# Dilated and forgetting mixers: splits dealt by need, evacuations in TensorE's order, rows turned at a step's end

### What does this kernel compute?

```python
def mixer_b(h, mem_n, w_mem_kv, cos, sin, w_in, w_out):
    q, k, v, q_mem = split(h @ w_in)                 # 1024 x 2560
    q, k = apply_rope(q), apply_rope(k)              # 12 heads of 64
    for g, (window, dilation) in enumerate(((128, 1), (512, 4), (2048, 16))):
        o, l = dilated_window_attention(q[g], k[g], v[g], window, dilation)   # 4 heads each
    merged = sum(softmax(lses) * outs)               # 256 wide
    y = concatenate([merged, memory_attention(q_mem, mem_n, w_mem_kv)])       # 4 more heads
    return y @ w_out                                 # 512 x 1024

def mixer_c(h, mem_n, w_mem_kv, w_in, forget_bias, w_out):
    q, k, v, f_logit, q_mem = split(h @ w_in)        # 1024 x 2572
    log_f = log_sigmoid(f_logit + forget_bias)
    att = forgetting_attention(q, k, v, log_f)       # scores + cumsum(log_f) differences, causal
    y = concatenate([att, memory_attention(q_mem, mem_n, w_mem_kv)])
    return y @ w_out                                 # 1024 x 1024
```

### Which lines change?

`DEAL` names for each group of blocks the row tiles it covers, and moves some output blocks: in the dilated mixer, block 0 of the upper tile comes at step 19 and block 1 of the upper tile after the last turn. `split_limits` says for each step how far units are split: as far as TensorE touches them two steps later, instead of two units a step. VectorE evacuates the first two chunks in the order t0 chunk 0, t0 chunk 1, t1 chunk 0, t1 chunk 1, with at most two splits between, and signals chunk 0 before them. The turning of rows moves from the middle of a step to its end, on all three engines, and one step number down.

```diff
--- before.py
+++ after.py
@@ -339,40 +339,46 @@
             "mix_c": [[(0, GRP), (MIX, GRP)], [(3 * MIX, HEADS1 + MEMW)], [(GRP, GRP), (MIX + GRP, GRP)],
                       [(2 * MIX, HALF)], [(2 * GRP, GRP), (MIX + 2 * GRP, GRP)], [(2 * MIX + HALF, GRP)]],
         }
+        BOTH, LOWER, UPPER = range(TT), range(1), range(1, TT)
         DEAL = {
-            "mix_b": [("in", 2, 0, 4), ("in", 3, 5, 6), ("in", 4, 7, 10), ("in", 5, 11, 14), ("out", 0, 15, 16),
-                      ("out", 1, 17, 18)],
-            "mix_c": [("in", 2, 0, 3), ("in", 3, 4, 6), ("in", 4, 7, 10), ("in", 5, 11, 13), ("out", 0, 13, 14),
-                      ("out", 1, 15, 15), ("out", 2, 16, 17), ("out", 3, 18, 18)],
+            "mix_b": [("in", 2, BOTH, 0, 4), ("in", 3, BOTH, 5, 6), ("in", 4, BOTH, 7, 10), ("in", 5, BOTH, 11, 14),
+                      ("out", 0, LOWER, 16, 16), ("out", 1, LOWER, 18, 18), ("out", 0, UPPER, 19, 19)],
+            "mix_c": [("in", 2, BOTH, 0, 3), ("in", 3, BOTH, 4, 6), ("in", 4, BOTH, 7, 10), ("in", 5, BOTH, 11, 14),
+                      ("out", 0, BOTH, 14, 15), ("out", 1, BOTH, 15, 16), ("out", 2, BOTH, 16, 17),
+                      ("out", 3, BOTH, 18, 18), ("out", 4, LOWER, 19, 19), ("out", 5, LOWER, 19, 19)],
         }
         OUT_ORDER = {"mix_b": [2, 3, 0, 1], "mix_c": [6, 7, 0, 1, 2, 3, 4, 5]}
-        OUT_AHEAD = {"mix_b": 2, "mix_c": 6}
-        TURN_AT = {"mix_b": {13: 1, 20: 0}, "mix_c": {9: 3, 13: 0, 17: 1, 20: 2}}
+        TURN_AT = {"mix_b": {12: 1, 20: 0}, "mix_c": {8: 3, 12: 0, 16: 1, 20: 2}}
         PLACED = {"mix_b": {1: 8}, "mix_c": {3: 4, 0: 8, 1: 12, 2: 16}}
 
         def quanta(kind):
 
             cut = [[] for _ in range(max(TURN_AT[kind]))]
-            early = 0
-            for what, d, first, last in DEAL[kind]:
-                cells = [(what, d, t, u) for t in range(TT) for u in range(CHUNK_UNITS if what == "in" else 1)]
+            for what, d, ts, first, last in DEAL[kind]:
+                cells = [(what, d, t, u) for t in ts for u in range(CHUNK_UNITS if what == "in" else 1)]
                 for i, cell in enumerate(cells):
                     cut[first + i * (last - first + 1) // len(cells)].append(cell)
-                early += what == "out"
-            cut[-1] += [("out", k, 0, 0) for k in range(early, OUT_AHEAD[kind])]
-            rest = [("out", k, 0, 0) for k in range(max(early, OUT_AHEAD[kind]), OUT_K[kind])]
-            return cut, rest + [("out", k, TT - 1, 0) for k in range(early, OUT_K[kind])]
+            dealt = {cell for part in cut for cell in part}
+            rest = [("out", k, t, 0) for t in range(TT) for k in range(OUT_K[kind])]
+            return cut, [cell for cell in rest if cell not in dealt]
 
         def early_out(kind):
-            return sum(what == "out" for what, *_ in DEAL[kind])
-
-        def used_by(kind):
+            return sum(what == "out" and TT - 1 in ts for what, _, ts, *_ in DEAL[kind])
+
+        def units_by(kind, t):
 
             got, n_ = [], 2 * CHUNK_UNITS
             for part in quanta(kind)[0]:
-                n_ += sum(q[2] == TT - 1 for q in part)
+                n_ += sum(q[2] == t for q in part)
                 got.append(n_)
             return got
+
+        def split_limits(kind):
+
+            touched, used = units_by(kind, 0), units_by(kind, TT - 1)
+            last = len(used) - 1
+            return [min(touched[min(s + 2, last)], (used[s - 1] if s else 2 * CHUNK_UNITS) + RING) if s < last - 2
+                    else used[s - 1] + RING for s in range(last + 1)]
 
         MIXERS = ("mix_a", "mix_b", "mix_c", "nsa", "stick", "conv", "moba")
         WIDTH = {"mix_a": A_IN, "mix_b": B_IN, "mix_c": C_IN, "nsa": NSA_IN, "stick": 3 * D,
@@ -1019,7 +1025,6 @@
                         turned_p.append(turn_p(heads, step - 3, base))
                     if kind == "mix_c" and step == 2:
                         running_sums()
-                    turn_y(step)
                     if 0 <= step - 1 < n_heads:
                         score(heads, step - 1, base, turned_qk)
                     if 0 <= step - 4 < n_heads:
@@ -1028,6 +1033,7 @@
                                 pe.wait_ge(g_taken[t], g + heads[step - 4]["v_taken"])
                         weigh(heads, step - 4, base, turned_p)
                     dense(cut[step])
+                    turn_y(step)
                 turn_y(n_heads + 4)
                 dense(rest)
                 c["att"] = base + n_heads
@@ -1415,10 +1421,8 @@
 
                 normed()
                 n, heads, nch = c["unit"], plan(kind), len(widths_of(kind))
-                base, n_heads, used = c["att"], len(heads), used_by(kind)
-                ahead(n + RING)
-                for d in range(2):
-                    ahead(n + (d + 1) * CHUNK_UNITS + RING)
+                base, n_heads, limits = c["att"], len(heads), split_limits(kind)
+                ahead(n + RING + 2)
                 if "lead" in hooks:
                     hooks["lead"]()
                 for step in range(n_heads + 5):
@@ -1428,18 +1432,18 @@
                         copy_p(heads[step - 3], step - 3)
                     if (step, "sums") in hooks:
                         hooks[step, "sums"]()
+                    if 0 <= step - 1 < n_heads:
+                        exps(heads[step - 1], step - 1, base)
+                    if step < n_heads + 4:
+                        ahead(n + limits[step])
+                    if (step, "shares") in hooks:
+                        hooks[step, "shares"]()
                     grp = TURN_AT[kind].get(step)
                     if grp is not None:
                         bank = t_read(c["T"])
                         fn(hid_hi[:, 2 * grp:2 * grp + 2, :], bank[:, :].rearrange("p (k s) -> p k s", k=2), ACT.Copy)\
                             .then_inc(turn_hi, 1)
                         c.up("T")
-                    if 0 <= step - 1 < n_heads:
-                        exps(heads[step - 1], step - 1, base)
-                    if step < n_heads + 4:
-                        ahead(min(c["split"] + 2, n + (used[step - 1] if step else 2 * CHUNK_UNITS) + RING))
-                    if (step, "shares") in hooks:
-                        hooks[step, "shares"]()
                 c["att"] = base + n_heads
                 c["unit"] = n + nch * CHUNK_UNITS + OUT_K[kind]
                 c.up("chunk", nch)
@@ -1959,12 +1963,16 @@
                         dve.wait_ge(unit_used, n + (d + 1) * CHUNK_UNITS)
                     evac(d, t)
 
-                for d in range(2):
-                    for t in range(TT):
-                        take(d, t)
-                    ahead(n + (d + 1) * CHUNK_UNITS + RING)
-                    if ("chunk", d) in hooks:
-                        hooks["chunk", d]()
+                take(0, 0)
+                take(1, 0)
+                take(0, 1)
+                if ("chunk", 0) in hooks:
+                    hooks["chunk", 0]()
+                ahead(n + RING + 1)
+                take(1, 1)
+                ahead(n + RING + 2)
+                if ("chunk", 1) in hooks:
+                    hooks["chunk", 1]()
 
                 def finished(part):
                     for what, d, t, u in part:
@@ -1981,19 +1989,19 @@
                         c.up("T")
                     if kind == "mix_c" and step == 2:
                         c.up("T")
+                    if 0 <= step - 4 < n_heads:
+                        place(heads[step - 4], step - 4, base)
+                    if step < n_heads + 4:
+                        ahead(n + limits[step])
+                        finished(cut[step])
+                    if (step, "after") in hooks:
+                        hooks[step, "after"]()
                     grp = TURN_AT[kind].get(step)
                     if grp is not None:
                         at = slice(2 * grp, 2 * grp + 2)
                         turned_lo(mix_lo[:, at, :], hid_hi[:, at, :], c["T"], 2)
                         c.up("turn")
                         c.up("T")
-                    if 0 <= step - 4 < n_heads:
-                        place(heads[step - 4], step - 4, base)
-                    if step < n_heads + 4:
-                        ahead(min(c["split"] + 2, n + (used[step - 1] if step else 2 * CHUNK_UNITS) + RING))
-                        finished(cut[step])
-                    if (step, "after") in hooks:
-                        hooks[step, "after"]()
                 c["att"] = base + n_heads
                 c["unit"] = n + nch * CHUNK_UNITS
                 c.up("g", nch)
```

### What does the profiler show before the change?

One profiled execution on the slowest core, in us unless ns is written; L12 is line 12 of the kernel. 1 busy time (PEld: TensorE's weight loads), 2 busy tenths in 40 slices (PEclk: granted clock), 3 DMA queues, 4 the chain that ended last, 5 costly groups with the idle time before them and its releaser, 6 DMA issues.

```text
span 3571.8 us, 52163 instructions
## 1 busy us (share of the span) xinstructions
PE 3351.2 (94%) x19516; PEld 2900.5 (81%) x19516; DVE 1992.5 (56%) x2832; ACT 1645.2 (46%) x2477; POOL 204.0 (6%) x239
## 2 busy tenths in 40 slices
PE   6998999998999999999998999799969998999899
PEld 5976988876988977898976987688758877887697
DVE  5555546565556655555555555555555555556564
ACT  4444444444444444444434444544444446445453
POOL 1011000000001000101001001010000000001100
PEclk9998999998999999999997998899989999999899
DMA  6552655542555643555552654045514550455254
GB/s 200 188 180 95 194 176 184 187 138 83 171 188 177 194 137 94 171 188 182 188 176 83 207 182 159 20 143 192 179 53 165 181 172 1 166 194 178 76 189 153
DMA packets 399915, 551.98 MB, mean 155 GB/s; under 512 B 34960, under 2 KB 235744, under 8 KB 399744
## 3 DMA queue, kind: packets, MB, share of 16 engines
q1 hardware_dynamic: 395936, 536.10, 46.7%
q0 software_dynamic: 2976, 10.81, 0.9%
q10 hardware_dynamic: 832, 2.74, 0.2%
HBM read 548.47 MB, written 1.05 MB: 154 GB/s over the span
## 4 chain that ended last, share of the span: by engine, by line
PE 79%; DVE 11%; ACT 4%; DMA 3%; issue 1%; SPq 1%; POOL 0%; DVEq 0%; ACTq 0%; POOLq 0%
PE G L714 14%; PE G L718 14%; PE G L715 13%; PE G L806 10%; PE G L808 10%; PE G L807 10%; DVE ring_lo_sb L1692 4%; PE T L690 2%; PE G L1175 1%; ACT ring_hi_sb L1246 1%; DVE act_hi_sb L1706 1%; DVE act_lo_sb L1716 1%; SPq L501 1%; PE O L929 1%; PE S L900 1%
## 5 line engine op out<-in xcount | busy, mean ns | idle before, releaser
L1692 DVE TENSOR_TENSOR ring_lo_sb<-ring_sb,ring_hi_sb 128x1024 fp32r<-128x1024 f32 (+2 forms) x996 | 1204.7, 1225 | 704.9 <-ACT ring_hi_sb L1246 686.5
L1246 ACT ACTIVATE ring_hi_sb<-ring_sb 128x1024 fp32r<-128x1024 f32 (+1 forms) x1028 | 1061.9, 1044 | 875.0 <-DMA ring_sb<-ffn_w_down 222.0
L806 PE MATMUL G<-act_hi_sb,ring_hi_sb 128*128 128x256 f32 x3072 | 861.4, 280 | 2.3 <-DVE ring_lo_sb L1692 2.0
L807 PE MATMUL G<-act_lo_sb,ring_hi_sb 128*128 128x256 f32 x3072 | 856.0, 279 | 0.0
L808 PE MATMUL G<-act_hi_sb,ring_lo_sb 128*128 128x256 f32 x3072 | 855.7, 279 | 0.0
L714 PE MATMUL G<-ring_hi_sb,hid_hi_sb 128*128 128x512 f32 x1456 | 583.5, 401 | 16.8 <-DVE hid_lo_sb L1725 8.1
L806 PEld LDWEIGHTS G<-act_hi_sb,ring_hi_sb 128*128 128x128 f32 x3072 | 576.6, 188 | 5.6 <-DVE ring_lo_sb L1692 5.2
L715 PE MATMUL G<-ring_lo_sb,hid_hi_sb 128*128 128x512 f32 x1456 | 580.7, 399 | 0.0
L808 PEld LDWEIGHTS G<-act_hi_sb,ring_lo_sb 128*128 128x128 f32 x3072 | 576.7, 188 | 0.0
L807 PEld LDWEIGHTS G<-act_lo_sb,ring_hi_sb 128*128 128x128 f32 x3072 | 575.6, 187 | 0.0
L718 PE MATMUL G<-ring_hi_sb,hid_lo_sb 128*128 128x512 f32 x1408 | 559.0, 397 | 0.0
(11 more groups left out here) (230 smaller groups left out, 2575.7 us busy)
## 6 DMA issues: line engine op xcount, KB each, us to landing
ring_sb<-ffn_w_gate_up SPq DMA_DIRECT2D x704, 256.0 KB, 3.9
ring_sb<-ffn_w_down SPq DMA_DIRECT2D x352, 256.0 KB, 3.6
ring_sb<-mlp_w_up SPq DMA_DIRECT2D x256, 256.0 KB, 3.7
ring_sb<-mlp_w_down SPq DMA_DIRECT2D x256, 256.0 KB, 3.7
ring_sb<-a_w_in SPq DMA_DIRECT2D x48, 256.0 KB, 4.2
ring_sb<-sb_w_in SPq DMA_DIRECT2D x48, 256.0 KB, 4.0
ring_sb<-moba_w_in SPq DMA_DIRECT2D x48, 256.0 KB, 3.9
ring_sb<-nsa_w_in SPq DMA_DIRECT2D x40, 256.0 KB, 4.0
```

What stands on the lines that cost most here:

```text
L806: mm(dst, hi, act_hi[:, kt, :], start=(kt == 0 and f == 0), stop=False, skip_group_check=True)
L807: mm(dst, hi, act_lo[:, kt, :], start=False, stop=False, skip_group_check=True)
L1246: fn(ring_hi[:, s_, :, 0:w], ring[:, s_, :, 0:w], ACT.Copy).then_inc(hi_ready, 1)
L1692: v.tensor_tensor(ring_lo[:, s_, :, 0:w], ring[:, s_, :, 0:w], ring_hi[:, s_, :, 0:w], ALU.subtract).then_inc(lo_ready, 1)
```

### What were the times without the change?

| | before |
|---|---|
| median of 3 runs | 3574.28 us |
| profiled execution, its own time | 3573.49 us |
| its span in the profile | 3571.8 us |
| TensorE matmul, busy | 3351.2 us (94%) |
| TensorE weight load, busy | 2900.5 us (81%) |
| VectorE, busy | 1992.5 us (56%) |
| ScalarE, busy | 1645.2 us (46%) |
| mean granted TensorE clock | 0.966 |
| VectorE's subtraction of a unit, line 1692 | 1225 ns mean, 996 times |
| share of the chain that ended last: TensorE, VectorE, ScalarE, DMA | 79%, 11%, 4%, 3% |

### What did the forecast say?

The prediction took TensorE to bound the kernel nearly everywhere, with gains only from its idle time and slow clock in the two mixers. Its terms, -7 - 2 - 1.5 + 2 + 1 = -7.5 us from 3574.3, gave 3567 us, range 3558 to 3575.

### What happened to the run time?

New time over old: 0.9956, so close to no change.

The changed kernel takes 3557.68 us (median of 10 runs, 3545.10 to 3569.44), the kernel before in the same comparison 3572.39 us (median of 10, 3565.97 to 3586.93). The ratio is 0.9956, with a 95% interval of 0.9939 to 0.9973: 14.7 us or 0.4% less. The profiled execution took 3553.03 us, with a span of 3551.3 us and a mean granted clock of 0.970 (before 0.966).

The account below looks back on a forecast made before the run.

Parts of the forecast that it names:

- VectorE evacuates in TensorE's order at the opening, with few splits between: First steps of both mixers: TensorE's waits of 3.1 and 5.2 us on VectorE shrink; 7 of 8.3 us won.
- 2 us of clock: After those waits in both mixers: low granted clock loses 5.1 us of full-speed work; 2 us taken back.
- Splits that come two steps before use may add short waits: In the mixers' steps: splits no longer made far ahead may add short waits; 1 us of cost.
- The turn of rows at a step's end: Step ends in the mixers: copy and subtraction stand directly before the next step's transposes; four turns cost 2 us.
- A block of the projection moved behind the last turn: End of the dilated mixer: six products move into TensorE's idle time during normalisation; 1.5 us won.
- The strongest way to the other side: Turns at step ends: each waits about 2.5 us more, late splits stall products; ends near 3580 us, no chance given.

### Why was the prediction right and wrong?

The prediction was a small gain, 3567 us out of 3574.3, with a range of 3558 to 3575 us. The direction and the size class (within 0.5%) were right; the measured median of 3557.7 us lies just under the range, and the gain of 14.7 us is twice the 7.5 us forecast. The two mixers' lengths in the traces shrank by 9.9 and 5.0 us, as much as the medians within their interval, so the gain is theirs, as was forecast.

**The main cause** is that VectorE's splits of weight units no longer stand in front of what TensorE waits for next, at the first step and in the middle. With the old opening put back the mixers were 6.6 and 7.6 us longer, with the old split schedule put back 6.4 and 1.3 us longer. In the middle of the dilated mixer the stretch from the eighth to the 11th weighted sum took 19.8 and 20.4 us in the two kernels with the old schedule and 13.0 to 13.6 in the six with the new one. The kernel before with these two parts alone ran 23.1 us under the kernel before (ratio 0.9939, interval 0.9920 to 0.9958); its mixers were 10.2 and 9.8 us shorter. The other two parts of the change gave some of it back.

Point by point:

- *VectorE evacuates in TensorE's order at the opening, with few splits between: 7 of the 8.3 us of waits won, and 2 us of clock.* Right in mechanism, too small. Put back alone it costs 14.2 us. The waits themselves (4.5 and 5.7 us in that kernel) are 10.2 of them; most of the rest is the slow clock that follows. Between the kernel before and the changed one, the first weighted sum came 4.4 and 6.8 us earlier, 11.2 together. Behind the first waits TensorE ran at half speed for 3.4 and 6.8 us before and not at all in the changed kernel. That is the 5.1 us of work that the prediction read, but it took back only 2 of them. The same product of 512 columns takes 0.43 us in a slow stretch and 0.23 in a fast one; the Trainium skill ("TensorE: Matmul & The Clock Gate", Wait — 56ns, not 53.3ns?) states 426.7 and 215.7 ns from start to start at 1.2 and 2.4 GHz. The first agrees; at full clock this kernel's traces show about 233, and that is the figure to use here.
- *Splits that come two steps before use may add short waits: 1 us of cost.* **This is the step that failed, by its sign.** Put back alone, the old schedule costs 7.7 us (6.4 + 1.3), so the new one is a gain and not a cost. The prediction asked only whether a unit would be ready when TensorE needs it. It did not ask what a split delays on VectorE. At two splits a step, 2.36 us of subtraction stood at each of steps 10 and 11 of the dilated mixer, the second ahead of the next score's mask and maximum. ScalarE's exponentials waited for the maximum, its copy of queries and keys waited for the exponentials, and TensorE waited 2.8 us for the bank, and then ran at half speed for 6.8 us, which loses 3.4 us of work: 2.8 + 3.4 = 6.2 us, which is what the changed kernel wins there. The new schedule has these pairs of splits at steps 9 and 10, and none at steps 11 to 13. A rival reading, that this wait went because the turn of rows left the middle of the step, was tried: with the old turning put back the wait stayed away (0.4 us) and the dilated mixer was 2.2 us shorter, while with the old schedule put back a wait of 3.4 us stood at the turn, and the stretch around it was 6.8 us longer. The mixer was 6.4 us longer in all: 6.7 us were lost early, where the old schedule meets the new opening, and 9.2 won back behind the 15th weighted sum, where the old schedule has no six splits on one step.
- *The turn of rows at a step's end: 2 us of cost.* Right in sign and mechanism. It costs 5.4 us (2.2 + 3.2): the next step's transposes wait for the subtraction that frees the bank, 1.1 us in the dilated mixer and 3.9 in two waits, the longest 2.8, in the forgetting one. Half-speed time grows with it: over both mixers 17.1 us with the old turning, 27.3 with the new.
- *A block of the projection moved behind the last turn: 1.5 us of gain.* Wrong. With the old dealing put back the dilated mixer was 0.5 us shorter, the forgetting one 2.7. TensorE waits there for VectorE in any case: the last weighted sum starts 120.1 us into the dilated mixer with either dealing. A block taken from in front of such a wait wins nothing and has to be done later.
- *Not in the prediction at all:* for the last three steps the new schedule does not go by TensorE's needs but fills the ring. That puts six splits on step 17 of 20, 6.9 us of VectorE's time in one piece, and the last weighted sum waits behind them. So the changed kernel was 17.2 and 8.6 us ahead of the kernel before at the 15th weighted sum and only 9.9 and 5.0 at the end. With at most two splits in each of the last three steps the mixers were 1.7 and 6.5 us shorter still.
- *The strongest way to the other side*, that every turn would wait out exponentials and up to four splits and the whole end near 3580 us, did not come: the four waits are 1.1 us or less but for one of 2.8.

The single reversals add up to 14.2 + 7.7 - 5.4 - 3.2 = 13.3 us of gain, the lengths to 14.9; 1.6 us lie in how the parts act on one another. That this is little is partly luck: the old schedule with the new opening loses 6.7 us at the first steps of the dilated mixer, where the kernel before loses 1.2 behind its own opening, and is 9.2 us faster behind the 15th weighted sum. Why the forgetting mixer is 2.7 us worse with its new dealing was not settled. The longest of its waits at a turn is 2.8 us with it and 1.1 with the old, and only the new one has 3.4 us at half speed behind that wait; but the schedule of splits is worked out from the dealing and changed with it at steps 9 to 11.

### What carries over to other kernels?

Where an engine serves both a far-ahead supply and a short chain that the busiest engine waits on, place the supply work by what it stands in front of, not only by when it is needed: two subtractions of 1.2 us in front of a maximum were worth 6 us with the clock behind them, and six in a row at the end another 1.7 and 6.5. When a schedule changes, write out how many units fall on each step before pricing it. And follow a wait back over every engine before crediting a fix to the instruction that shows it; a part put back alone costs one run. Compare it station by station and not by its sum: the 6.4 us of the old schedule were 15.6 us lost by the 15th weighted sum and 9.2 won back behind it.

### What did the runs show that was not expected?

- Waits of TensorE of 2.8 to 5.7 us cost clearly more than their length, with the slow clock behind them: 14.2 us for the opening, where the waits were 10.2, and 6.2 us in the middle of the dilated mixer, where the wait was 2.8.
- A longer wait is not a longer way. Ahead of the dilated mixer's last weighted sum TensorE waited 7.6 us in the changed kernel and 9.2 with the old turning or the old dealing put back, but it started that sum within 0.6 us of the same time; in the changed kernel the products ahead of the wait ran at half speed.
- The feed-forward stages, which the change does not touch and which keep TensorE over 99% busy at a granted clock of 1.00, took different times for the same work in different executions: between 900 and 1077 us of the kernel before 177, for the same stage 172 in the changed one, and for the next stage 170 against 173, the other way. From the dilated mixer's end to the forgetting mixer's start the eight traces took 395.7 to 405.5 us. The profile does not say why. This is more than half the gain, and is why the parts were measured by the mixers' lengths, whose untouched first 26 us agree within 0.1 us from trace to trace.
